# A mixed layer on one core: sample masks on ScalarE, norm roots ahead of the pool's differences, token indices ahead of gate products, attention steps after half of the forget rows

**Profile.** The page is one execution under the profiler, slowest core; times in us unless marked ns, Lnnn a source line. Parts: engine busy times, 40 slices in busy tenths (PEclk is TensorE's granted clock), DMA queues, the critical chain, the costliest instruction groups (busy, mean ns, idle before and its releaser), DMA issues. The chain is left out here.

```text
span 1186.6 us, 17657 instructions
## 1 busy us (share of the span) xinstructions
PE 1071.5 (90%) x6043; PEld 863.3 (73%) x6043; DVE 810.8 (68%) x1035; ACT 544.3 (46%) x659; POOL 291.8 (25%) x212
## 2 busy tenths in 40 slices
PE   5999999989787868888869999489999999999995
PEld 4869999979663545555548887378888888888884
DVE  6714799959673545655544334689898898898883
ACT  4314542223323323433442111178787777787782
POOL 4010444210321000000000000024454554544631
PEclk9998999999876688988889999599999999999998
DMA  6300211120212455555274121599989999875643
GB/s 224 65 1 18 54 38 52 36 74 2 73 20 81 142 160 158 155 160 167 60 258 186 74 91 72 192 354 405 386 302 335 387 401 390 276 229 167 194 109 51
DMA packets 96814, 195.84 MB, mean 165 GB/s; under 512 B 18539, under 2 KB 72144, under 8 KB 84444
## 3 DMA queue, kind: packets, MB, share of 16 engines
q1 hardware_dynamic: 88684, 165.96, 40.2%
q0 software_dynamic: 7776, 27.99, 9.1%
q10 hardware_dynamic: 288, 1.05, 0.2%
HBM read 209.12 MB, written 23.89 MB: 196 GB/s over the span
## 5 line engine op out<-in xcount | busy, mean ns | idle before, releaser
L2302 PE MATMUL ps<-low,hgT_hi 128*128 128x512 f32 x352 | 139.1, 395 | 0.0
L185 PE MATMUL ps<-hT_hi,wz_hi 128*128 128x352 f32 x384 | 128.1, 334 | 0.0
L185 PE MATMUL ps<-hT_lo,wz_hi 128*128 128x352 f32 x384 | 125.0, 326 | 0.0
L185 PE MATMUL ps<-hT_hi,wz_lo 128*128 128x352 f32 x384 | 124.9, 325 | 0.0
L2213 DVE TENSOR_TENSOR low<-wg,wg_hi 128x2048 fp32r<-128x2048 f32 x44 | 100.6, 2286 | 10.4 <-PE ps L2303 9.3
L554 DVE SCALAR_TENSOR_TENSOR Z<-Z,tapT 128x512 f32<-128x512 f32 (+29 forms) x79 | 102.0, 1331 | 3.3 <-issue 0.4
L2092 POOL DMA_INDIRECT out_y_rows<-yo,scol x22 | 55.5, 2523 | 190.5 <-ACT yo L2160 172.5
L2223 DVE TENSOR_TENSOR low<-wu,wu_hi 128x2048 fp32r<-128x2048 f32 x44 | 98.8, 2283 | 1.1 <-ACT wu_hi L2132 1.1
L2233 DVE TENSOR_TENSOR low<-wd,wd_hi 128x2048 fp32r<-128x2048 f32 x42 | 95.5, 2285 | 0.8 <-ACT wd_hi L2138 0.4
L1661 POOL DMA_DIRECT2D normed_rows<-h x9 | 4.9, 543 | 363.4 <-DVE h L1724 363.4
L2125 ACT CAST wg_hi<-wg 128x2048 fp32r<-128x2048 f32 x44 | 82.0, 1907 | 11.5 <-DMA wg<-in_exp_w_gate 11.1
(11 more groups left out here) (458 smaller groups left out, 2494.9 us busy)
## 6 DMA issues: line engine op xcount, KB each, us to landing
wg<-in_exp_w_gate SPq DMA_DIRECT2D x44, 1024.0 KB
wu<-in_exp_w_up SPq DMA_DIRECT2D x44, 1024.0 KB
wd<-in_exp_w_down SPq DMA_DIRECT2D x44, 1024.0 KB
kpg<-in_cache_k SPq DMA_DIRECT2D x128, 128.0 KB, 2.1
vpg<-in_cache_v SPq DMA_DIRECT2D x128, 128.0 KB, 2.5
wz<-in_w_in SPq DMA_DIRECT2D x16, 512.0 KB, 4.3
out_y_rows<-x SPq DMA_DIRECT2D x9, 512.0 KB, 2.6
x<-in_x_prompt SPq DMA_DIRECT2D x8, 512.0 KB, 11.5
```

Of the source, the lines that this page charges most:

```text
L185: i = e.matmul(out, a, b, start=(k == n == 0), stop=(k == len(pairs) - 1 and n == 2))
L2302: e.matmul(ps[:, 2 * b + n, :], rows_hi[:, k, :], low(b, c)[:, k - c * KC // 2, :], start=False, stop=False)
```

**Timings so far.**

- time, median of 3 runs: 1191.99 us (1187.37 to 1192.76)
- the profiled execution: 1188.56 us, span 1186.6 us
- PE busy: 1071.5 us (90%)
- DVE busy: 810.8 us (68%)
- ACT busy: 544.3 us (46%)
- POOL busy: 291.8 us (25%)
- DMA moved: 195.84 MB, mean 165 GB/s

**Computes.**

```python
def layer(x, p, gla_s0, conv_prefix, pool_prefix, fox_past, start):
    h = rms_norm(x, p['norm1_g'])
    z = h @ p['w_in']
    ...
    o_gla, gla_state = gla_run(gla_s0, gheads(g_q), gheads(g_k), gheads(g_v), gheads(log_alpha))
    o_gla = rms_norm(o_gla.astype(x.dtype), p['gla_norm_g'].reshape(GLA_HEADS, HEAD_DIM)) * jax.nn.silu(gheads(g_g))
    ...
    o_fox = fox_run(fq, fk, fv, log_f, fox_past).reshape(bsz, seq_len, GROUP_WIDTH)
    ...
    o_conv = jax.nn.silu(layer_norm(causal_dwconv(u_ext, p['conv_w'], p['conv_b']), p['conv_ln_g'], p['conv_ln_b']))
    o_pool, pool_state = pool_mix(p_u, pool_prefix, start, p['pool_w'], p['pool_scale'])
    mix = jnp.concatenate([o_gla, o_fox, o_conv.astype(x.dtype), o_pool], axis=-1)
    x = x + mix @ p['w_out']
    x = x + hier_moe(rms_norm(x, p['norm2_g']), ...)
```

**Modification.** The eight sample masks (`vmask`) are made by ScalarE behind its silu. The scaled sample states (`SSsc`) are made two tiles later. TensorE's norm products wait for the sample products to be read (`ss_read`), not for the new sample states. VectorE does the gated product and the reciprocal roots before the pool's differences, TensorE spreads the roots before the pool's products, and the pool's products use banks 6 and 7 in turn.

In `fox`, four of the eight forget rows (columns 0 to 511 of each head) are made ahead of step 0, the other four in steps 4 to 7; the page sums are made in steps 0 to 2, in another bank; ScalarE's two silus stand ahead of the forget rows; the clearing of old semaphores on GpSimd stands behind `qbd`.

In the routing the 18 one-hot comparisons become two, and `gidx` is made ahead of the gate products.

```diff
@@ -877,6 +877,9 @@
                     e.wait_ge(kt_mm, t + 1)
                     e.copy(kout[:, t, :] if t < NT - 1 else ksamp[:], ps[0:rows_of(t), t % 2, 0:W]).then_inc(kt_out, 1)
                 e.activation(m.Z[:, ZG:ZG + 2, :], m.Z[:, ZG:ZG + 2, :], ACT.Silu).then_inc(silu, 1)
+                for b in range(DEC_B):
+                    i = e.activation(vmask[:, b, :], m.V[0:NS, NT - 1, 0:W], ACT.Copy, scale=m.sampmask[:, DEC_L * b + DEC_L - 1:DEC_L * b + DEC_L])
+                i.then_inc(vm_ready, 1)
                 for t in range(NT):
                     r = rows_of(t)
                     e.wait_ge(o_mm, t + 1)
@@ -890,7 +893,7 @@
                     c, k = n // 3, n % 3
                     w0, w1 = ((0, 512), (512, SEQ), (SEQ, TOK))[k]
                     e.wait_ge(p_mm, n + 1)
-                    e.activation(m.mixT[:, 6 + c, w0:w1], ps[:, n % 4, 0:w1 - w0], ACT.Copy, scale=m.pscale[:, c:c + 1]).then_inc(p_out, 1)
+                    e.activation(m.mixT[:, 6 + c, w0:w1], ps[:, 6 + n % 2, 0:w1 - w0], ACT.Copy, scale=m.pscale[:, c:c + 1]).then_inc(p_out, 1)
 
             @block.vector
             def _(e):
@@ -946,11 +949,7 @@
                 e.tensor_copy(S[:], Sall[:, :, :, NT - 2]).then_inc(s_out, 1)
                 for t in range(2, NT):
                     mask_scores(t)
-                    if t == 3:
-                        for b in range(DEC_B):
-                            i = e.tensor_scalar(vmask[:, b, :], m.V[0:NS, NT - 1, 0:W], m.sampmask[:, DEC_L * b + DEC_L - 1:DEC_L * b + DEC_L], None, ALU.mult)
-                        i.then_inc(vm_ready, 1)
-                    if t == 4:
+                    if t == 6:
                         e.wait_ge(st_in, 16 * (H + 1))
                         for c in range(2):
                             i = e.tensor_tensor(SSsc[:, c], SS[:, c], e_mid[:, c, NT - 1:NC].unsqueeze(2).broadcast_to([P, DEC_B, HD]), ALU.mult)
@@ -966,9 +965,17 @@
                 for c in range(2):
                     scaled = lambda x: x[:, c, NT - 1:NC].unsqueeze(2).broadcast_to([P, DEC_B, HD])
                     e.tensor_tensor(SS[:, c], SS[:, c], scaled(e_last), ALU.mult)
-                    e.tensor_tensor(KVs[:, c], ps[:, 6 + c, :].rearrange("p (b e) -> p b e", b=DEC_B), scaled(e_dlm), ALU.mult)
+                    i = e.tensor_tensor(KVs[:, c], ps[:, 6 + c, :].rearrange("p (b e) -> p b e", b=DEC_B), scaled(e_dlm), ALU.mult)
+                i.then_inc(ss_read, 1)
                 e.drain()
                 e.tensor_tensor(SS[:], SS[:], KVs, ALU.add).then_inc(ss_out, 1)
+                e.wait_ge(silu, 1)
+                e.wait_ge(o_out, NT)
+                for c in range(2):
+                    e.scalar_tensor_tensor(out=QE[:, c], in0=QE[:, c], scalar=m.gla_g[:, c:c + 1], in1=m.Z[:, ZG + c, :], op0=ALU.mult, op1=ALU.mult)
+                e.wait_ge(n_std, 1)
+                e.reciprocal(rec[:, 0:NT - 1, :], std[:, 0:NT - 1, :])
+                e.reciprocal(rec[0:NS, NT - 1, :], std[0:NS, NT - 1, :]).then_inc(n_rec, 1)
                 e.wait_ge(p_d, 1)
                 for g, w in enumerate(WINDOWS):
                     o, c = HD * (g % 2), g // 2
@@ -1083,7 +1083,7 @@
                         i.then_inc(ss_mm, 1)
                     if t + 2 < NT:
                         scores(t + 2)
-                e.wait_ge(ss_out, 1)
+                e.wait_ge(ss_read, 1)
                 for t in range(NT):
                     e.wait_ge(n_sq, t + 1)
                     for c in range(2):
@@ -1091,19 +1091,8 @@
                                      start=True, stop=True, skip_group_check=True)
                 i.then_inc(n_ms, 1)
                 e.wait_ge(a_out, NT)
-                e.wait_ge(p_diff, 1)
-                for n in range(6):
-                    c, k = n // 3, n % 3
-                    src, w = ((pa[:, c, PMAX:PMAX + 512], 512), (pa[:, c, PMAX + 512:], 512), (pxs[:, c, :, PMAX:], NS))[k]
-                    to = ps[:, n % 4, 0:w]
-                    if k == 2:
-                        to = to.rearrange("p (b l) -> p b l", l=DEC_L)
-                    if n >= 4:
-                        e.wait_ge(p_out, n - 3)
-                    e.matmul(to, m.poolw[:, c, :], src, start=True, stop=True).then_inc(p_mm, 1)
                 e.wait_ge(n_rec, 1)
                 e.wait_ge(o_out, NT)
-                e.wait_ge(p_out, 6)
                 for n in range(6):
                     c, k = n // 3, n % 3
                     for t in ((0, 1, 2, 3), (4, 5, 6, 7), (NT - 1,))[k]:
@@ -1112,6 +1101,16 @@
                             i = e.matmul(ps[HD * j:HD * j + HD, n, t % 4 * P:t % 4 * P + r], rec[0:r, t, 2 * c + j:2 * c + j + 1].broadcast_to([r, HD]),
                                          m.ident[0:r, 0:r], start=True, stop=True, skip_group_check=True)
                     i.then_inc(n_spread, 1)
+                e.wait_ge(p_diff, 1)
+                for n in range(6):
+                    c, k = n // 3, n % 3
+                    src, w = ((pa[:, c, PMAX:PMAX + 512], 512), (pa[:, c, PMAX + 512:], 512), (pxs[:, c, :, PMAX:], NS))[k]
+                    to = ps[:, 6 + n % 2, 0:w]
+                    if k == 2:
+                        to = to.rearrange("p (b l) -> p b l", l=DEC_L)
+                    if n >= 2:
+                        e.wait_ge(p_out, n - 1)
+                    e.matmul(to, m.poolw[:, c, :], src, start=True, stop=True).then_inc(p_mm, 1)
 
 
 def fox(nc, m):
@@ -1173,6 +1172,7 @@
         N = len(steps)
         assert N == DEC_B * NQ
         LAST = N + 5
+        REST_AT, FAR = H, 4 * H
         groups = lambda n: steps[n][0] // 4 + 1
 
 
@@ -1230,23 +1230,25 @@
                 e.memset(S[:], NEG)
                 e.memset(qbd[:], 0.0)
                 e.drain()
-                for old in m.old_sems:
-                    e.sem_clear(old)
 
                 for h in range(H):
                     o, c = HD * (h % 2), h // 2
                     e.tensor_copy(qbd[o:o + HD, c, :, 0, :, h], m.Z[o:o + HD, ZFQ + c, SEQ:TOK].rearrange("p (b l) -> p b l", l=DEC_L))
                     e.drain()
                 e.drain().then_inc(qbd_ready, 1)
+                for old in m.old_sems:
+                    e.sem_clear(old)
 
             @block.scalar
             def _(e):
-                for n in range(2 * H):
-                    e.wait_ge(ck_mm, n + 1)
-                    e.copy(ck[:, n // 2, n % 2 * 512:n % 2 * 512 + 512], ps[:, n % 4, :]).then_inc(ck_out, 1)
+                def forget_row(k):
+                    e.wait_ge(ck_mm, k + 1)
+                    e.copy(ck[:, k % H, k // H * 512:k // H * 512 + 512], ps[:, k if k < H else 1, :]).then_inc(ck_out, 1)
 
                 for n in range(2):
                     e.activation(m.mixT[:, 4 + n, :], m.Z[:, ZCB + n, :], ACT.Silu, bias=m.ln_b[:, n:n + 1]).then_inc(silu_done, 1)
+                for k in range(H):
+                    forget_row(k)
                 for n in range(LAST):
                     if n < N:
 
@@ -1256,6 +1258,8 @@
                         if n >= NQ:
                             e.wait_ge(s_q, n // NQ)
                         e.copy(kT[n % NQ][:, 0, :], ps[:, 5, :]).then_inc(k_o0, 1)
+                    if REST_AT <= n < REST_AT + H:
+                        forget_row(H + n - REST_AT)
                     b = sample_at(n, 3)
                     if b is not None:
                         e.wait_ge(s_shift, b + 1)
@@ -1296,43 +1300,47 @@
...
+                def page_totals():
+                    e.wait_ge(lf_in, 16)
...
+                    e.tensor_copy(tot[:], cpg[:, :, PAGE - 1]).then_inc(page_sums, 1)
+
+                def page_carries():
+                    e.wait_ge(sums_mm, 1)
...
+                    e.drain().then_inc(page_sums, 1)
+
+                def page_bias():
+                    e.wait_ge(sums_mm, 2)
...
+                    e.drain().then_inc(page_sums, 1)
+
@@ -1386,6 +1394,10 @@
 
                         i, h = steps[n]
                         nk, s = (i + 1) * P, sc[n % 4]
+                        if n == 0:
+                            e.wait_ge(ck_out, H)
+                        if n == FAR:
+                            e.wait_ge(ck_out, 2 * H)
                         e.wait_ge(p_sc, n + 1)
                         if n >= 4:
                             e.wait_ge(p_tr, last_of(n - 4))
@@ -1412,6 +1424,8 @@
                         if n >= NQ:
                             e.wait_ge(s_q, n // NQ)
                         e.tensor_copy(kT[n % NQ][:, 1, :], ps[:, 6, :]).then_inc(k_o1, 1)
+                    if n < 3:
+                        (page_totals, page_carries, page_bias)[n]()
                     for phase, work in ((1, sample_scores), (2, sample_max), (3, sample_sum)):
                         b = sample_at(n, phase)
                         if b is not None:
@@ -1429,29 +1443,34 @@
...
+                def forget_row(k):
+                    h = k % H
+                    if k > H:
```

(103 more changed lines are left out.)

**Effect.** Faster: a run takes 1.1% less time than it did.

The changed kernel takes 1178.63 us (median of 4 executions, 1177.49 to 1179.27) against 1192.38 us for the kernel before beside it (median of 4): ratio 0.9892, 95% interval 0.9864 to 0.9921, 13.75 us less. The profiled execution took 1179.27 us, that of before 1188.56 us, both at a mean granted TensorE clock of 0.932. This pair is 9.3 us apart, and its spans 9.7 us (1186.6 and 1176.9 us), so the traces hold some two thirds of the difference of the medians. Both numbers are right; the rest is taken up under Why. One execution of the kernel before, beside the last two experiments, took 1527.23 us at a granted clock of 0.647 and is left out of every ratio; it is in the median of 1191.49 us, which would be 1191.34 without it.

A forecast was written before the change was run, and what follows sets the result against it. The prediction took TensorE and VectorE to bound the gated attention, the cache page stream the paged attention, and token indices the routing; 4 + 6 + 0.7 = 10.7 us, from 1192.0 to 1181.3 us, range 1177 to 1188 us.

The forecast's parts named there:

- Gated attention, 4 us: Gated attention, 318 to 364 us: masks leaving VectorE and earlier norm products, less a new wait for the roots, net 4 us earlier.
- The gains in the forecast: Gated attention: TensorE's 2.92 us idle goes, taken as 4.5 us with cold products; the norm products' 1.33 us wait goes too.
- charged for roots ahead of the pool: Gated attention: the pool's differences stand behind the roots, so VectorE waits some 4 us; the pool's products come last.
- Forget-gate attention, 6 us at the start: Paged attention: with half the forget rows, step 0 comes before 382 us and the second sample's pages follow directly, 6 us.
- Carried to the stage's end: Paged attention: the page stream, even at 142 to 167 GB/s up to 564 us, limits the stage; 6 us reach its end.
- Routing, 0.7 us: Routing: the index step at 763.05 no longer stands behind the gate products and moves ahead by 0.7 us.

**Why the prediction was right, and where a step of it missed.**

**Main cause.** Two things shorten the kernel. The eight sample masks no longer stand on VectorE between two score masks, where TensorE waited 2.92 us for the second of these: with that change alone the kernel went from 1191.49 to 1185.19 us. And SyncE goes from the first sample's key pages to the second's without a gap, because half of the forget rows and all page sums no longer stand ahead of the step that frees the first page buffers: when one added wait held the second sample's pages, and nothing else was changed, the kernel took 1183.91 us in place of 1178.63. The kernel before with only the masks on ScalarE (and the sample states scaled two tiles later) and the new forget-gate stage took 1177.43 us. The earlier norm products, the order of roots and pool, and the routing added nothing that the medians show.

The forecast was 1181.3 us (1177 to 1188), 10.7 us less than before; measured were 1178.63 us and 13.75 us. The near hit is in part luck: the traced pair is 9.7 us apart, of which 0.97 lie ahead of the change, the forget-gate term was too large by the traces and the gated one too small, and some 4 us of the medians are in no trace. The steps of the forecast:

- *Gated attention, 4 us.* The traces have 5.08 us less between the issue of the prompt's state and the first key page (46.32 to 41.24). The masks alone brought 3.86 us there. The gains in the forecast add up to 5.8 us, so some 1.8 us were charged for roots ahead of the pool, and this charge was mis-sized: VectorE's wait did come, at 4.59 us, but with the old order put back the stage took 0.67 us more, and the kernel 1178.84 us. What I did not see: behind the roots the pool's products come right after the spreading, with TensorE's granted clock at 1.00 in place of 0.50, and the first four take half of their time (1.98 us for 3.75).
- *Forget-gate attention, 6 us at the start.* Forecast was a second sample whose pages follow the first's directly, and so they do: 35.05 us for 40.20 from the first key page to the first value page, 5.15 us. What TensorE gained by it stands in its own rows. In the kernel before, it waited for the second sample's value pages, which SyncE issued from 431.48 to 439.36 us:

```profile
442.29 3.44 PE L1493 MATMUL ps<-vpg,S_fox 128*16 128x256 f32 x32 [5.21 <-DMA vpg<-in_cache_v]
```

  In the changed kernel these pages were issued from 420.04 to 428.81 us, and the same products began at 432.09 us without a wait for them, 73.3 us behind the first key page in place of 77.5.
- *"Carried to the stage's end", with the page stream as the limit of the whole stage: this step missed.* In the traced pair the stage as a whole is 3.52 us shorter, not 6; by the medians, the old stage in the changed kernel cost 5.5 us. The even 142 to 167 GB/s on the page did not prove the stream to be the limit all along. In the changed kernel the pages of the last sample and TensorE's first use of them stand like this in the timeline (SyncE's list, then TensorE's):

```profile
533.71 16.82 SPq L1207 DMA_DIRECT2D kpg<-in_cache_k  x16
...
552.77 1.07 PE L1540 MATMUL ps<-ident,kpg 128*128 128x128 f32 x8
```

  The first four of these sixteen pages were issued by about 538 us (533.71 + 4 x 1.05), and were used 15 us later. There the engines set the pace. In step 12, the first with the fourth sample's pages, there was no such slack: its pages were issued from 429.57 to about 433.8, land about 2 us later by the page's median, and are transposed at 435.99 us. The last wait of TensorE for a page that the changed kernel's timeline shows is this one, before the middle of the stage:

```profile
457.55 3.54 PE L1512 MATMUL ps<-vpg,S_fox 128*16 128x256 f32 x32 [1.43 <-DMA vpg<-in_cache_v]
```

  The stream holds TensorE at a few places in the first half of the stage (1.62 us at 368.66 is the longest) and nowhere that is seen behind that. So a page stream that starts earlier is not carried through to the end in full.
- *Routing, 0.7 us.* From the issue of the first expert's weights the token indices come 0.99 us sooner (9.15 to 8.16 us) and the first transposes of the gathered rows 0.42 us sooner (14.97 to 14.55 us); to the end of the span it is 0.74 us (432.70 to 431.96). The index step did move as forecast. That this is worth 0.7 us is not shown: the same stretch took 432.43 and 432.47 us in two other kernels with the old routing and 431.96 to 434.86 us in five with the new one, and a kernel with the old routing and both main parts was no slower than the changed one (1177.43 us).
- *What the sum had no term for: the granted clock.* The lower it is, the longer an execution of the same kernel takes, by and large (25 executions of the kernel before, 10 of the changed kernel with the masks back on VectorE, 10 of it with the old forget-gate stage, 4 of the changed kernel; the rows between those shown are left out):

| granted clock, mean of the execution | kernel before, us | masks on VectorE, us | old forget-gate stage, us | changed, us |
|---|---|---|---|---|
| 0.935 to 0.940 | 1183.70 | 1179.79, 1183.14 | 1177.53 to 1182.12 | 1177.49 |
| 0.931 or 0.932 | 1189.19 to 1190.41 | 1183.36 to 1187.07 | 1183.82, 1184.51 | 1178.29 to 1179.27 |
| 0.928 or less | 1191.18 to 1199.15 | 1185.71 to 1189.68 | 1187.64 to 1188.36 | none |

  At 0.931 or 0.932 the kernels before and after are 9.3 us (the profiled pair) to 11 us apart (means 1189.9 and 1178.8 us), close to the forecast's 10.7. The other 3 to 4 us of the medians go with the clock: 13 of the 25 executions of the kernel before were granted 0.928 or less, and none of the four of the changed kernel. That is a correlation. The clock may be granted more often because of the change, and then these us belong to it; no run separates the two. At equal clock the old forget-gate stage costs 5 us (1183.82 and 1184.51 against 1178.8), as its medians say.

The clock also moves within a stage. In the changed kernel with the old order of roots and pool, the forget-gate stage, whose instructions are the same, ran like this (stretches in us; the columns are the length, the busy time of each engine with its instructions, the granted clock, the DMA share and GB/s):

```profile
380.00:400.00 20.00, 17.55 (x62) 8.28 (x62) 9.48 (x27) 5.43 (x16) 0.00 (x0) 0.50 0.52 151
400.00:420.00 20.00, 19.11 (x89) 9.94 (x85) 6.39 (x19) 4.92 (x15) 0.00 (x0) 0.53 0.48 145
420.00:440.00 20.00, 16.55 (x142) 10.15 (x141) 12.96 (x38) 7.55 (x22) 0.00 (x0) 1.00 0.59 169
```

and in the changed kernel:

```profile
380.00:400.00 20.00, 17.46 (x79) 8.46 (x77) 11.43 (x34) 6.05 (x17) 0.00 (x0) 0.68 0.50 151
400.00:420.00 20.00, 18.63 (x112) 9.19 (x112) 8.69 (x27) 6.27 (x18) 0.00 (x0) 0.74 0.46 144
420.00:440.00 20.00, 16.75 (x133) 10.12 (x132) 11.88 (x34) 6.07 (x17) 0.00 (x0) 0.91 0.57 173
```

A mean of 0.50 is TensorE's lower level, 1.2 GHz, throughout; 1.00 is 2.4 GHz. The first kernel did 89 matmuls in 400 to 420 us and the second 112, with TensorE over 90% busy in both. Still the first kernel's stage was the shorter one in the end (243.13 us against 244.01). The Trainium skill, "TensorE: Matmul & The Clock Gate", section "What's actually happening", has two levels, 1.2 and 2.4 GHz, and a change between them whose moment differs from run to run. The two levels agree with the 0.50 and the 1.00; a moment that differs from run to run of one kernel no run here can show, as each kernel has one trace.

**What stays open.** How much of the earlier pages reaches the end of the forget-gate stage differs from trace to trace, with the granted clock. In the changed kernel with the old order of roots and pool, step 12 came hardly sooner after the stage's first key page than before the change (82.6 us against 82.9), and the kernel was still as fast as the changed one. In the traced execution of the changed kernel with the old forget-gate stage, the fastest of ten and at clock 0.940, that stage took 242.35 us, less than the new one's 244.01, though TensorE waited 4.95 us for value pages; the 5.5 us stand only in the medians and at equal clock. Nor is it shown why the kernels with both main parts and no held pages kept to 1172.1 to 1179.3 us over 12 executions while the others spread over 7 to 15 us, or why the masks on VectorE cost 8.1 us by the medians and 2.81 us in their own stage. One trace for each kernel can't settle that; the clock of the untraced executions is known only as a mean.

**What to carry to other kernels.**

An engine off the critical path can still own the gap that matters. Here 6 us of small masks on VectorE, and forget rows and page sums placed ahead of the first step that frees a page buffer, cost more than any reordering at the end of a stage brought. An even transfer rate does not make the stream the limit of a stage: compare, step by step, when data is issued and when it is first used, and look for the waits of the engine that uses it. And compare two traces only at like granted clock; if the kernel's time follows that clock, state the effect at equal clock as well as by medians.

**What the runs showed of the hardware.**

VectorE's small operations were stretched while GpSimd added in the same stretch. In the kernel before the eight masks, each 32x256, took 334 ns at the least and 1995 ns at the most:

```profile
L951 DVE TENSOR_SCALAR vmask<-V,sampmask x8: 334/414/1995, 322.5 to 328.2; 32x256 f32<-32x256 f32 x8
```

The columns are least, median and most, in ns. The two long ones are one of 1995 ns that began at 323.4 us and one of 1992 ns that began at 326.3. Each began within 0.3 us of the start of one of these additions of GpSimd and ended within 0.2 us of its end:

```profile
323.25 2.04 POOL L866 TENSOR_TENSOR mixT<-mixT 64x1037 f32<-64x1037 f32 x1
...
326.12 2.04 POOL L866 TENSOR_TENSOR mixT<-mixT 128x1037 f32<-128x1037 f32 x1
```

The same was so with the masks put back on VectorE in the changed kernel: 1996 ns from 323.1 and 1992 ns from 325.9 us, beside additions of 2.04 us from 322.88 and 325.75. The scaling of the sample states, 128x512, was stretched too:

```profile
L956 DVE TENSOR_TENSOR bsum<-SS,pos_id_i x2: 672/1528/2385, 329.2 to 329.8; 128x512 f32<-128x512 f32 x2
L969 DVE TENSOR_TENSOR bsum<-ps,pos_id_i x2: 683/683/683, 340.3 to 341.5; 128x512 f32<-128x512 f32 x2
```

The first line lies in GpSimd's additions for the pool (318.6 to 335.3 us): the one of 672 ns began at 329.2 us, just ahead of an addition (329.34, 2.26 us), and the one of 2385 ns at 329.8, inside it. The second line lies behind all additions. So does this one, which like the first has two inputs from SBUF:

```profile
339.67 0.69 DVE L968 TENSOR_TENSOR SS<-SS,pos_id_i 128x512 f32<-128x512 f32 x1
```

On ScalarE, in the changed kernel, the masks took:

```profile
L881 ACT ACTIVATE vmask<-V,sampmask x8: 491/493/494, 309.6 to 312.4; 32x256 f32<-32x256 f32 x8
```

A mask is slower there than VectorE's median (493 ns against 414), but evenly so, and it falls mostly where ScalarE had nothing to do and GpSimd does not yet add (its additions begin at 317.65 us). The Trainium skill, "GPSIMD Engine Reference", section "Specifications", has GpSimd share its interfaces to SBUF with VectorE, with contention for VectorE instructions in a two-port mode or with two inputs from SBUF. The state scaling, with two inputs from SBUF, agrees (2385 ns for the one that began inside an addition, against 0.69 us with GpSimd at rest). The masks have one tensor and one number for each partition as inputs, and whether they ran in such a mode no row shows. No run here moved GpSimd's additions, so that they are the cause is argued from the times and not shown.
